# Expert layer: skipping repeats among the second half's own picks in the second table

## The diff under test

In the second table, a pick of the second half is now also skipped when its expert is among the last eight picks of the second half at another place that is kept: picks 8 to 15 keep the first of equal places, and picks 0 to 7 are skipped if picks 8 to 15 hold their expert. Repeats within picks 0 to 7 stay. PE transposes the last eight picks into a row (`late_rows`), `mark_late` searches it, and the index of skipped rows goes past the table's end. The weights (gate times activation) of all 16 picks of the second half are split in three bf16 parts and summed by expert (`split_weights`, `place_weights`, `equal_late`, `add_late`), and the sums become the weights of picks 8 to 15. Those are turned last, after part of the `mix` steps. The exchange of blocks now counts the kept rows of both tables and is done one group of rows later. The first table's gathers and the order of all gathers stay.

```diff
@@ -63,7 +63,10 @@
 
 COEF_BANKS = (0, 1, 6, 7)
 MIX_BANK, TURN_BANK = 2, 3
-COUNT_GROUP, TURN_GROUP = 4, 6
+COUNT_GROUP, TURN_GROUP = 5, 7
+LATE = 8
+LATE_SEEN = LATE * P
+LATE_MATCHES = 4
 BLOCK = 8
 BLOCKS = P // BLOCK
 RING = 11
@@ -293,6 +296,8 @@
         swap = comb.rearrange("p h n -> p (h n)")[:, 0:P]
         every = hot[:, 0, 0:P]
         turn_in = scratch(PICKS)
+        late_u, late_f = scratch(TOPK).bitcast(U32), scratch(TOPK)
+        late_keep, kept_late = scratch(TOPK), scratch(TOPK)
         pick_v = scratch(PICKS).bitcast(U32)
         gate_left = scratch(2 * PICKS).rearrange("p (h c k) -> p h c k", h=PAIR, c=2)
         gate_parts = scratch(PAIR * 32).bitcast(BF16).rearrange("p (h c k) -> p h c k", h=PAIR, c=4)
@@ -303,6 +308,9 @@
 
         spread = at(O_KB + 1024, PICKS * ROWS).rearrange("p (m r) -> p m r", m=PICKS)
         expert_row = at(o_ediff, (SEEN + TOPK) // 2).bitcast(U16)
+        late_row = at(o_ediff + (SEEN + TOPK) // 2 + TOPK * ROWS, (LATE_SEEN + LATE) // 2).bitcast(U16)
+        late_match = [at(O_RT + k * LATE_SEEN // 2, LATE_SEEN // 2).bitcast(BF16) for k in range(LATE_MATCHES)]
+        late_t = at(O_G, LATE_SEEN, PARTS * ROWS)
         unturned = at(o_ediff + (SEEN + TOPK) // 2, TOPK * ROWS)
         match = [at(O_G + k * SEEN // 2, SEEN // 2).bitcast(BF16) for k in range(MATCHES)]
         dot_out = at(O_M2 + 1536, D // 2).bitcast(BF16)
@@ -636,6 +644,10 @@
             for n in range(4 * TOPK):
                 if n == 12:
                     pick_exp(1)
+                if n == 16:
+                    for b in range(2):
+                        act.wait_ge(s_erow, 5 + b)
+                        copy(late_row[:, 512 * b:512 * (b + 1)], ps[:, COEF_BANKS[b], :]).then_inc(s_erowc, 1)
                 act.wait_ge(s_cut, n + 1)
                 if n >= 4:
 
@@ -652,15 +664,18 @@
             act.activation(hid_all, ps[:, 5, :], ACT.Gelu_apprx_tanh).then_inc(s_cross, 1)
             def turned_copy(n, first, end, src):
 
-                act.wait_ge(s_erow, 5 + n)
+                act.wait_ge(s_erow, 7 + n)
                 copy(spread[:, first:end, :].rearrange("p m r -> p (m r)"), src).then_inc(s_erowc, 1)
 
             turned_copy(0, TOPK, TOPK + 8, ps[:, TURN_BANK, 0:T])
             act.wait_ge(s_cadd, PICKS)
             for b in range(4):
                 copy(coef_t[:, 512 * b:512 * (b + 1)], ps[0:PARTS * ROWS, COEF_BANKS[b], :]).then_inc(s_erowc, 1)
-            turned_copy(1, TOPK + 8, PICKS, ps[:, TURN_BANK, T:2 * T])
-            turned_copy(2, 0, TOPK, ps[:, 4, :])
+            turned_copy(1, 0, TOPK, ps[:, 4, :])
+            act.wait_ge(s_cadd, PICKS + TOPK)
+            for b in range(2):
+                copy(late_t[:, 512 * b:512 * (b + 1)], ps[0:PARTS * ROWS, COEF_BANKS[b], :]).then_inc(s_erowc, 1)
+            turned_copy(2, TOPK + 8, PICKS, ps[:, TURN_BANK, T:2 * T])
             act.activation(root_warm, eps_sb, ACT.Sqrt)
             deviation(1, x1)
 
@@ -1044,13 +1059,35 @@
                 if k == 0:
                     pe.wait_ge(s_gat, 3 if h else 1)
                 if m == 0:
-                    pe.wait_ge(s_erowc, 4)
+                    pe.wait_ge(s_erowc, 6)
                 pe.wait_ge(s_match, m + 1)
                 for b in range(4):
                     last = pe.matmul(ps[0:PARTS * ROWS, COEF_BANKS[b], :],
                                      gate_at[h][:, k].rearrange("p c r -> p (c r)"),
                                      match[m % MATCHES][:, 512 * b:512 * (b + 1)], start=m == 0, stop=m == PICKS - 1)
                 last.then_inc(s_cadd, 1)
+
+            def late_rows():
+
+                pe.wait_ge(s_pick, 3)
+                pe.wait_ge(s_erowc, 4)
+                for g in range(LATE):
+                    last = pe.transpose(ps[:, COEF_BANKS[g // 4], P * (g % 4):P * (g % 4 + 1)],
+                                        pick_f[:, 1, LATE + g:LATE + g + 1].to_broadcast([P, P]), ident)
+                    if g % 4 == 3:
+                        last.then_inc(s_erow, 1)
+
+            def add_late(first, n):
+
+                if first == 0:
+                    pe.wait_ge(s_gat, 5)
+                for k in range(first, first + n):
+                    pe.wait_ge(s_match, PICKS + k + 1)
+                    for b in range(2):
+                        last = pe.matmul(ps[0:PARTS * ROWS, COEF_BANKS[b], :], gate_at[0][:, k].rearrange("p c r -> p (c r)"),
+                                         late_match[k % LATE_MATCHES][:, 512 * b:512 * (b + 1)],
+                                         start=k == 0, stop=k == TOPK - 1)
+                    last.then_inc(s_cadd, 1)
 
             def cut_rows(n):
 
@@ -1107,6 +1144,8 @@
                 key_scores(h)
             for n in range(4 * TOPK):
                 if n == 12:
+                    late_rows()
+                if n == 20:
                     for m in range(3):
                         add_coefficients(m)
                 cut_rows(n)
@@ -1135,19 +1174,39 @@
                 if m == 5:
                     turn(0, ps[:, TURN_BANK, 0:T], unturned[:, 0:T])
                 if m == 18:
-                    pe.wait_ge(s_erowc, 5)
+                    pe.wait_ge(s_erowc, 7)
                 if m in (18, 25):
                     for n in range(4):
                         mix(n if m == 18 else 4 + n)
-            turn(1, ps[:, TURN_BANK, T:2 * T], unturned[:, T:2 * T])
-            pe.wait_ge(s_erowc, 9)
+            pe.wait_ge(s_erowc, 11)
             for g in range(TOPK):
                 last = pe.matmul(ps[:, 6, ROWS * g:ROWS * (g + 1)], coef_t[:, P * g:P * (g + 1)],
                                  delta[0:PARTS * ROWS, :], start=True, stop=True)
             last.then_inc(s_cross, 1)
-            turn(2, ps[:, 4, :], coef)
-            pe.wait_ge(s_erowc, 11)
-            for n in range(8, PICKS):
+            add_late(0, 4)
+            turn(1, ps[:, 4, :], coef)
+            add_late(4, 2)
+            pe.wait_ge(s_erowc, 12)
+            for n in range(8, 12):
+                mix(n)
+            add_late(6, 4)
+            for n in range(12, 16):
+                mix(n)
+            add_late(10, 6)
+            for n in range(16, 20):
+                mix(n)
+            pe.wait_ge(s_erowc, 14)
+            for g in range(LATE):
+                last = pe.matmul(ps[:, 5, ROWS * g:ROWS * (g + 1)], late_t[:, P * g:P * (g + 1)],
+                                 delta[0:PARTS * ROWS, :], start=True, stop=True)
+            last.then_inc(s_cross, 1)
+            for n in range(20, 22):
+                mix(n)
+            turn(2, ps[:, TURN_BANK, T:2 * T], unturned[:, T:2 * T])
+            for n in range(22, 24):
+                mix(n)
+            pe.wait_ge(s_erowc, 15)
+            for n in range(24, PICKS):
                 mix(n)
             totals(1)
 
@@ -1389,6 +1448,19 @@
                 dve.scalar_tensor_tensor(pick_u[:, h * TOPK + to.start:h * TOPK + to.stop], keep[:, h, to],
                                          -float(EXPERTS), past_end[:, h, to], ALU.mult, ALU.add).then_inc(s_mark, 1)
 
+            def mark_late():
+
+                dve.wait_ge(s_erowc, 6)
+                link(dve.tensor_copy(late_row[:, LATE_SEEN:LATE_SEEN + LATE], pick_f[:, 1, 0:LATE]))
+                dve.max_index(late_u[:, 0:LATE], pick_f[:, 1, 0:LATE], late_row[:, 0:LATE_SEEN + LATE])
+                link(dve.max_index(late_u[:, LATE:TOPK], pick_f[:, 1, LATE:TOPK], late_row[:, 0:LATE_SEEN]))
+                link(dve.tensor_copy(late_f, late_u))
+                dve.tensor_scalar(late_keep[:, 0:LATE], late_f[:, 0:LATE], LATE_SEEN - 0.5, None, ALU.is_gt)
+                link(dve.tensor_tensor(late_keep[:, LATE:TOPK], late_f[:, LATE:TOPK], own_place[:, 0:LATE], ALU.is_equal))
+                link(dve.tensor_tensor(kept_late, late_keep, keep[:, 1, :], ALU.mult))
+                dve.scalar_tensor_tensor(turn_in[:, TOPK:PICKS], kept_late, -float(EXPERTS), past_end[:, 1, :],
+                                         ALU.mult, ALU.add)
+
             def gates_of(h):
 
                 dve.wait_ge(s_gexp, h + 1)
@@ -1427,9 +1499,37 @@
                 of = slice(8 * half, 8 * half + 8)
                 dve.wait_ge(s_gelu, half + 1)
                 link(dve.tensor_tensor(weight[:, of], hidden[:, of], pick_gate[:, 1, of], ALU.mult))
-                dve.tensor_tensor(unturned[:, T * half:T * (half + 1)].rearrange("p (m r) -> p m r", m=8),
-                                  weight[:, of].unsqueeze(2).to_broadcast([P, 8, ROWS]),
-                                  delta.unsqueeze(1).to_broadcast([P, 8, ROWS]), ALU.mult).then_inc(s_spread, 1)
+                if half == 0:
+                    link(dve.tensor_tensor(late_f[:, of], weight[:, of], late_keep[:, of], ALU.mult))
+                    dve.tensor_tensor(unturned[:, 0:T].rearrange("p (m r) -> p m r", m=8),
+                                      late_f[:, of].unsqueeze(2).to_broadcast([P, 8, ROWS]),
```

(47 more changed lines are left out.)

## The computation

```python
def peer_ffn(x, w_q, sub_keys, u_tab, v_tab):
    ...
    q = (xf @ w_q).reshape(n_tok, PEER_HEADS, 2, PEER_DKEY // 2)
    s = jnp.einsum('nhcd,hckd->nhck', q, sub_keys).astype(jnp.float32)
    s_top, i_top = lax.top_k(s, PEER_TOPK)
    comb = (s_top[:, :, 0, :, None] + s_top[:, :, 1, None, :]).reshape(n_tok, PEER_HEADS, -1)
    cand = (i_top[:, :, 0, :, None] * PEER_NKEYS + i_top[:, :, 1, None, :]).reshape(n_tok, PEER_HEADS, -1)
    s_fin, pos = lax.top_k(comb, PEER_TOPK)
    experts = jnp.take_along_axis(cand, pos, axis=-1)
    gate = jax.nn.softmax(s_fin, axis=-1)
    ...
        hid = jax.nn.gelu(jnp.einsum('cd,chkd->chk', xc, u_tab[ec]).astype(jnp.float32))
        return jnp.einsum('chk,chkd->cd', (gc * hid).astype(v_tab.dtype), v_tab[ec])
    ...

def reference(...):
    ...
        y = jnp.sum(gates * up, axis=2) @ w_out[l]
        x = layer_norm(ALPHA * x + y, ln1_g[l], ln1_b[l])
        x = layer_norm(ALPHA * x + peer_ffn(x, peer_wq[l], peer_keys[l], peer_u[l], peer_v[l]), ln2_g[l], ln2_b[l])
```

## The kernel as it stood

| | |
|---|---|
| median of 3 runs | 766.63 us (765.85 to 768.1) |
| the profiled execution's own time | 762.93 us |
| its span, slowest core (core 7) | 761.1 us |
| spans of the 8 cores | 756.5 to 761.1 us |
| HBM read over the span | 257.90 MB |

### Its profile

The page is one execution under the profiler, slowest core; times in us unless marked ns, Lnnn a source line. Parts: engine busy times, 40 slices in busy tenths (PEclk is TensorE's granted clock), DMA queues, the critical chain, the costliest instruction groups (busy, mean ns, idle before and its releaser), DMA issues.

```text
span 761.1 us, 8714 instructions; the slowest of 8 cores (756.5 to 761.1 us)
## 1 busy us (share of the span) xinstructions
PE 616.9 (81%) x3723; PEld 253.7 (33%) x3723; DVE 153.6 (20%) x335; ACT 105.5 (14%) x217; POOL 92.0 (12%) x72
## 2 busy tenths in 40 slices
PE   0599989889988999999999667656657899599845
PEld 0134333323333533433544211001224565345200
DVE  0000001000001052200202000001186465863001
ACT  0001201001020020001303101001012455301100
POOL 0000000000000000000000000000033348953310
PEclk9999999999998888888889868555786999989785
DMA  8999999999999999999999999999999999999994
GB/s 266 341 344 332 338 340 340 358 338 346 341 341 337 344 337 335 339 338 346 332 346 341 336 346 332 344 336 337 343 340 339 324 340 335 338 326 347 334 342 156
DMA packets 36821, 253.34 MB, mean 333 GB/s; under 512 B 5110, under 2 KB 5916, under 8 KB 6300
## 3 DMA queue, kind: packets, MB, share of 16 engines
q1 hardware_dynamic: 25920, 187.44, 72.3%
q0 software_dynamic: 9216, 60.94, 23.7%
q10 hardware_dynamic: 1646, 4.40, 1.8%
HBM read 257.90 MB, written 0.26 MB: 339 GB/s over the span
## 4 chain that ended last, share of the span: by engine, by line
DMA 59%; PE 37%; ACT 1%; issue 1%; DVE 1%; SPq 0%; POOL 0%; another core or an unknown queue 0%; POOLq 0%; ACTq 0%
DMA raw_ring<-in_stream 49%; PE ps L701 15%; PE ps L679 5%; PE ps L1065 4%; DMA main<-in_v_tab,work 4%; DMA raw_ring<-in_v_tab,work 4%; PE ps L1050 3%; DMA raw_ring<-in_u_tab,work 3%; PE ps L1084 3%; PE ps L1124 1%; PE ps L837 1%; PE ps L803 1%; PE ps L688 1%; ACT main L448 1%; PE ps L1093 0%
## 5 line engine op out<-in xcount | busy, mean ns | idle before, releaser
L701 PE MATMUL ps<-raw_ring,work 128*128 128x512 f32 x448 | 219.1, 646 | 17.1 <-DMA raw_ring<-in_stream 16.7
L679 PE MATMUL ps<-raw_ring,main 128*32 128x512 f32 x832 | 132.8, 740 | 39.9 <-DMA raw_ring<-in_stream 38.6
L448 ACT ACTIVATE main<-ps 128x512 f32<-128x512 f32 (+7 forms) x152 | 75.4, 521 | 451.9 <-PE ps L701 123.2
L701 PEld LDWEIGHTS ps<-raw_ring,work 128*128 128x128 f32 x448 | 89.5, 205 | 143.7 <-issue 118.7
L433 POOL DMA_INDIRECT main<-in_u_tab,work x9 | 13.8, 1536 | 565.4 <-DVE work L1389 561.1
L679 PEld LDWEIGHTS ps<-raw_ring,main 128*32 128x32 f32 x832 | 21.7, 119 | 126.6 <-DMA raw_ring<-in_stream 82.4
L433 POOL DMA_INDIRECT raw_ring<-in_v_tab,work x26 | 36.9, 1418 | 34.5 <-PE ps L1124 27.8
L1124 PE MATMUL ps<-raw_ring,main 128*32 128x512 f32 x208 | 30.7, 708 | 10.0 <-DMA raw_ring<-in_v_tab,work 8.0
L433 POOL DMA_INDIRECT raw_ring<-in_u_tab,work x23 | 32.6, 1418 | 32.9 <-DVE work L1389 12.6
L1101 PE MATMUL ps<-raw_ring,main 128*32 128x256 f32 x256 | 22.0, 483 | 16.7 <-DMA raw_ring<-in_stream 16.7
L1084 PE MATMUL ps<-main 128*32 128x128 f32 x512 | 27.9, 290 | 7.3 <-ACT main L448 6.9
(11 more groups left out here) (223 smaller groups left out, 380.3 us busy)
## 6 DMA issues: line engine op xcount, KB each, us to landing
raw_ring<-in_stream SPq DMA_DIRECT2D x176, 1024.0 KB, 9.2
work<-in_x_t SPq DMA_DIRECT2D x2, 1024.0 KB, 9.5
main<-in_mem_t ACTq DMA_DIRECT2D x1, 2048.0 KB, 21.1
main<-in_keys_t ACTq DMA_DIRECT2D x1, 1024.0 KB
main<-main ACTq DMA_DIRECT2D x24, 32.0 KB, 7.8
main<-in_packed SPq DMA_DIRECT2D x1, 511.0 KB, 18.0
raw_ring<-in_v_tab,work POOLq DMA_INDIRECT x26
main<-in_gates ACTq DMA_DIRECT2D x1, 384.0 KB, 11.9
```

The lines of the kernel that those rows point to most:

```text
L448: return act.activation(dst, src, ACT.Copy, **kw)
L679: last = pe.matmul(ps[ROWS * j:ROWS * (j + 1), bank, :], rows_t, w[:, BAND * j:BAND * (j + 1)], start=first, stop=final)
L701: last = pe.matmul(ps[:, 2 + t, :], x_of[:, 4 * (i % 4) + c, t * P:(t + 1) * P], w[:, c, :], start=i % 4 + c == 0, stop=i % 4 == 3 and c == 3)
```

## Measured

Run time stayed within half a per cent, up by 0.42%.

The changed kernel takes 769.2 us (median) against 765.6 us for the kernel before on the same chips. The ratio is 1.0042, with a 95% interval of 1.0027 to 1.0056: slower by 0.4%. The forecast was 765.1 us, faster by 0.2%. Four of the 22 executions of the changed kernel ran in a slower state and are left out of the ratio, so it stands for 3.2 us where the medians differ by 3.6.

What follows compares the result with a forecast made beforehand. The prediction took DMA to bound the kernel where the change acts: 2.0 us saved by skipped rows, less 0.5 us for uneven skipping, nothing for added work. So 766.6 less 1.5 gave 765.1 us, range 762.6 to 767.8.

Steps and rivals of the forecast that it cites:

- DMA sets the end: Second table's end: DMA engines full from 700 to about 750 us; from 733 us every matmul group waits for its gather.
- About 83 skipped rows, 0.68 MB, 2.0 us: Second table's gathers: new comparisons skip some 83 more rows of 8 KB, saving 2.0 us at 342 GB/s.
- Half a microsecond taken off for uneven skipping: Second table's gathers: skipped rows fall unevenly on 16 DMA engines, the fullest ends last; 0.5 us off the saving.
- The late sums on PE cost nothing: Second table's multiplications: 32 added matmuls, 12.5 us at most; start some 2 us later, catch up by the end; counted nothing.
- The strongest way to the other side: Kernel's end: PE at half clock does not catch up, about four groups left over, 769.5 us; slower given 0.09.
- The marks are turned one group later, well before the second table's gathers are issued, so nothing is counted: Turning of the marks: one group of U rows later, still well before the second table's gathers; no cost counted.

## Looking back

### Why the prediction was wrong

The prediction said 1.5 us faster; the kernel became 3.2 us slower by the ratio of 1.0042. The main cause is a delay in the gathers of the first table. The change counts the kept rows of the gathers on PE one group of cuts later (a group is four steps in which PE transposes fetched rows, about 4 us). On DVE the dot products of the first table's rows are queued behind the step that uses the count (`pair_blocks`), and the first dot product frees the buffer that the 19th gather waits for. POOL issues the gathers in a fixed order, so after 18 of them the DMA engines worked off what was queued and stood still: from 615 to 625 us their busy share fell from 0.88 to 1.00 before to 0.35 to 0.80 on six of eight cores. With the first two dot products moved ahead of `pair_blocks` the changed kernel took 763.4 us, 0.9959 of the kernel before; with only the count and the turning of the marks moved one group later, the kernel before took 769.4 us, 1.0045. The new work on DVE was not what came last: on every core DVE stood idle for 3.36 to 4.91 us before `pair_blocks`, waiting for the copy behind the count.

Point by point:

- *DMA sets the end.* Right. The last multiplications wait for their landings before and after. From 635 to 700 us the cores of the changed kernel move 335 to 341 GB/s at a share of 0.99 or 1.00. "DMA: Bandwidth & Descriptors" of the Trainium skill, under the measured bandwidths from HBM to SBUF, gives roughly 358 GB/s for each core when both cores of an HBM domain stream; the trace stays 5 to 6% below it.
- *About 83 skipped rows, 0.68 MB, 2.0 us.* The mechanism was right, the size too small. The queues show 0.66 to 1.04 MB by core, 0.87 MB on average, 2.6 us at 337 GB/s. With the same work but no skipping the kernel took 1.0081 of the kernel before, against 1.0042, so the skipping is worth 3.0 us (some 0.8 to 5.1 by the intervals). The estimate spread repeats evenly over all pairs of picks, which gives about a fifth too few here; why stays open.
- *Half a microsecond taken off for uneven skipping.* Not shown either way. With the two dot products moved ahead of `pair_blocks` in both kernels, the change is worth 3.3 us, more than the 2.6 us of the bytes, but the intervals (some 1.5 to 5.1 us) are too wide for half a microsecond.
- *The late sums on PE cost nothing.* Right as far as the end goes. The second table's multiplications began 7 us late on the slowest core, not 2 us, but had caught up by 744 us, and with the two dot products moved up in both kernels the change had its whole saving, though all late sums were still there. The strongest way to the other side was set here, at PE's end, and that is not how the time was lost.
- *The marks are turned one group later, well before the second table's gathers are issued, so nothing is counted.* This step failed. It put the later group at nothing; put alone into the kernel before, the later count and the later turning of the marks cost 3.4 us. It asked when the second table's gathers need the marks: they were issued from 646 us on (core 7 before), and there it was right. It did not ask who else stands behind the same step. The edit moves two things by one group, the turned marks and the count, and the count releases DVE, and DVE releases the buffers of the first table's gathers. In the trace before, the first of these gathers was issued at 611 to 615 us after POOL had been idle for 11 to 16 us with a dot product as the releaser, and one core's share was already 0.88 behind it. That was the row to read.

How the count came so late can be read on PE. From the place where the late picks are transposed to the count it takes 13.66 us after (586.55 to 600.21 us on core 4, at full clock) and it took 8.19 us before (588.79 to 596.98 us on core 0, at full clock too, from the comparison matmuls that stood there): one group of cuts more, about 4 us, the transposes of the late picks (1.09 us), and a wait of 0.53 us for ACT. That makes 5.5 us. The kernel before had less to spare: on core 0 the dot product had waited 3.64 us for its gather, and on cores 5 to 7 the first issue came only at 615.2 to 615.5 us. The rest of the delay on core 0 is a slow stretch of PE ahead of that place. The timeline of core 0 after has it:

```profile
587.87 1.09 PE L1102 MATMUL ps<-main 128*128 128x128 f32 x4
...
589.48 1.12 PE L1102 MATMUL ps<-main 128*128 128x128 f32 x4
...
592.26 0.66 PE L1102 MATMUL ps<-main 128*128 128x128 f32 x4
```

The same four transposes take 1.12 us at 1.2 GHz (granted 0.50 from 582 to 590 us) and 0.66 us at 2.4 GHz (granted 1.00 from 592 to 594 us). After a wait of 1.99 us for ACT at 580 us, core 0 ran at the lower level until about 591 us, and its granted clock from 575 to 600 us was 0.74, against 0.96 on core 4, which had no hole. "TensorE: Matmul & The Clock Gate" of the Trainium skill, in its part on the clock gate, says for the start of a kernel that the number of slow matmuls differs from run to run. The trace shows the like late in the kernel: the eight cores of this one execution were granted 0.74 to 0.96 from 575 to 600 us, and over all executions it was 0.70 to 0.96. In the kernel before such a stretch was nearly absorbed by the time to spare (cores 5 to 7 were granted 0.77 to 0.83, and their shares stayed at 0.88 to 1.00); with 5.5 us of it used up, it is not. How much of the 3.2 us falls to the later count and how much to the transposes and the search was not measured apart in the changed kernel. The kernel before with the later count alone lost 3.4 us; the changed kernel without skipping lost 6.2 us, and its share from 615 to 635 us fell to 0.57 and 0.58 on cores 1 and 3. That suggests that the transposes, the search and the waits for them deepen the hole; it is not shown, as the intervals of the two overlap (1.0027 to 1.0063 and 1.0057 to 1.0105) and the hole differs from execution to execution.

The sum closes roughly. On the slowest core after, 6.1 us of transfer were lost (shares of 0.46 and 0.93 in the two windows of 10 us from 615 us), less 2.6 us for 0.88 MB not fetched, is 3.5 us; the ratio says 3.2 us, and this core's own span grew by 4.6 us between the two profiled executions (759.4 to 764.0 us). The same sum for every core, with what each had already lost before taken off, gives 0.5 us more on average, as the spans do; single cores miss by up to 2.4 us. So the change hardly moves the average core. Cores 4 and 5, without a hole, gained 5.1 and 4.1 us, but the time is that of the slowest core, and cores 0 to 3, which have the deepest holes, end at 761.9 to 764.0 us.

The wait also hangs on the order of the gathers. The buffer of the 21st gather was free on core 0 before by about 600 us, when PE had cut its rows, but POOL first waits for the buffer of the 19th, until 611.99 us. Giving the free buffer to the 19th gather would be another remedy; no run tried it.

### What to carry to other kernels

When a step is moved later, follow every engine that waits for it in order, not only the consumer that the edit is about: an in-order engine carries the delay to all that is queued behind the step, and buffer releases among them start transfers. In a kernel that is bound by DMA, look for the longest idle time of the engine that issues the gathers, see what ends it, and compare that moment with the time at which the queued transfers run out. That time moves from execution to execution: in the changed kernel an issue at 616.9 us left the share of the next 10 us at 0.75, and in the kernel before with the dot products moved up one at 618.7 us left it at 0.99. Where a delay cannot be avoided, move the releasing work ahead of the wait: two dot products moved up turned 0.4% slower into 0.4% faster.

### What the runs showed that I had not expected

- Two numbers that add no instruction cost 1.0045 (1.0027 to 1.0063), because they put one small matmul a group of cuts later, some 4 us.
- A hole in the middle of the kernel is not made up by the end: the share is 0.99 to 1.00 from 635 to 740 us on every core before and after, so there is no idle transfer time left in which to make it up.
- The granted clock of PE from 575 to 600 us, in nearly the same instructions, varies from 0.70 to 0.96 between cores and runs. In one execution of the changed kernel core 0 began this stage 1.4 us after core 4 (574.23 and 572.80 us) and came to the late transposes 9.0 us after it (595.55 and 586.55 us).
